# Gate and branch products of a hybrid retention and attention block, computed transposed

### What does this kernel compute?

```python
p_ret = (silu(g_pre) * yn) @ w_br_ret           # yn: normalised retention output, 512 x 1024
p_diff = on @ w_br_diff                         # on: normalised differential attention output, 512 x 1024
mix = (sigmoid(u @ w_gr) * p_ret + sigmoid(u @ w_gd) * p_diff) @ w_out
x = x + ga_a * rmsnorm(mix)
f = modulate(rmsnorm(x), sh_f, sc_f)
x = x + ga_f * rmsnorm(peer_ffn(f))             # 128 of 16384 experts for each token: 512 x 128 rows gathered
```

### What does the change do?

Gate and branch products now have 128 weight columns as the stationary operand and all 512 tokens as the moving one, so that a piece has 2 chunks of 24 matmuls and the result has channels on the partitions. The four diff-branch pieces go first, then the four of retention. The branch inputs are turned inside gate chunks 6, 7, 10 and 11, and the copies and splits behind them are placed to suit. VectorE's last addition writes mT, and the turn of the sum and its copies are gone. The row vectors (`row_half`) are made inside the retention chunks. The load of x1 waits for the diff chunks, and the second half of w_out is loaded in two parts.

```diff
-    branch_raw = [ks(region_y[:, b * GW:(b + 1) * GW]) for b in range(2)]
     TW = KT * T
-    branch_hi = [ks(half_of("z_hi", "region_u", 0, TW)[:, :]), ks(half_of("on_hi", "wring", 0, TW)[:, :])]
-    branch_lo = [ks(half_of("z_lo", "region_z", 0, TW)[:, :]), ks(half_of("on_lo", "region_ab", TW, TW)[:, :])]
+    branch_hi = [ks(half_of("on_hi", "region_o", 0, TW)[:, :]), ks(half_of("z_hi", "region_ab", 0, TW)[:, :])]
+    branch_lo = [ks(half_of("on_lo", "tables", 0, TW)[:, :]), ks(half_of("z_lo", "region_ab", TW, TW)[:, :])]
+    turned = [ks(tables[:, 0:TW]), ks(region_y[:, TW:2 * TW])]
...
-    gate = work[:, :].rearrange("p (n t c) -> p n t c", n=4, t=NT)
+    gate = work[:, :].rearrange("p (g t) -> p g t", g=2 * KT)
...
-                sp.wait_ge(s("branch_turned"), NT)
+                sp.wait_ge(s("gate_split"), 7 + n)
             else:
                 sp.wait_ge(s("br_split"), n - 1)
-            load(branch_raw[n % 2], packed(w_branch, n), f"br_w_{n % 2}")
+            load(gate_raw[n % 2], packed(w_branch, n), f"br_w_{n % 2}")
+        sp.wait_ge(s("br_proj"), KT)
         load(x1, x_v, "ld_x2")
-        for b in range(2):
-            sp.wait_ge(s("br_proj"), 4 * (7 + b))
-            load(WC[b], packed(w_out, b), f"out_w_{b}")
+        sp.wait_ge(s("br_proj"), 14)
+        load(WC[0], packed(w_out, 0), "out_w_0")
+        sp.wait_ge(s("br_proj"), 16)
+        for k, name in ((0, "out_w_1"), (KT // 2, "out_w_1_end")):
+            load(WC[1][:, k:k + KT // 2, :], packed(w_out, 1)[:, k:k + KT // 2, :], name)
...
+        def chunk_product(out_ap, c, hi, lo, src, first=0, end=KT, between=None):
+
+            cols = slice(c * P, (c + 1) * P)
+            for k in range(first, end):
+                pe.matmul(out_ap, hi[:, k, cols], src[0][:, k, 0:T], start=(k == 0), stop=False)
+                pe.matmul(out_ap, hi[:, k, cols], src[1][:, k, 0:T], start=False, stop=False)
+                last = pe.matmul(out_ap, lo[:, k, cols], src[0][:, k, 0:T], start=False, stop=(k == KT - 1))
+                if between is not None and k == KT // 2 - 1:
+                    between()
             return last
...
-        def gate_first(t):
+        def gate_first(c, half):
 
             pe.wait_ge(s("gate_split"), 1)
             pe.wait_ge(s("d_row"), 2 * DH + 1)
             pe.wait_ge(s("d_tfree"), 6 * DH + 2)
-            slot_product(ps[:, 6 + t // 2, (t % 2) * G1:(t % 2 + 1) * G1], t, 0).then_inc(s("g_proj"), 1)
+            last = chunk_product(ps[:, 6 + c, :], c, slots[0][2], slots[0][1], (u_hi, u_lo),
+                                 half * KT // 2, (half + 1) * KT // 2)
+            if half == 1:
+                last.then_inc(s("g_proj"), 1)
...
-        def gate_piece(n, b, between=None, hi=None):
-            pe.wait_ge(s("gate_split"), n + 1)
-            for t in range(NT):
-                if hi is None:
-                    pe.wait_ge(s("g_free"), 4 * n + t + 1)
-                    slot_product(ps[:, t, 0:G1], t, b).then_inc(s("g_proj"), 1)
-                else:
-                    pe.wait_ge(s("g_free"), 4)
-                    product3(ps[:, t, 0:G1], t, lambda k: hi[:, k, :], lambda k: slots[b][1][:, k, :])\
-                        .then_inc(s("g_proj"), 1)
-                if between is not None:
-                    between(2 * t)
-                    between(2 * t + 1)
-
         def row_half(n):
 
             if n >= 2:
@@ -665,44 +666,41 @@
 
         def turn_branch(n):
 
-            t, src = n % NT, (y_sb if n < NT else o_sb)
+            t, src = n % NT, (o_sb if n < NT else y_sb)
             pe.wait_ge(s("branch_normed"), n + 1)
             if n >= 2:
                 pe.wait_ge(s("branch_copied"), n - 1)
             elif n == 1:
-                pe.wait_ge(s("row_copied"), 8)
+                pe.wait_ge(s("g_free"), 4 + 2)
             for k in range(KT):
                 last = pe.transpose(ps[:, 4 + 2 * (n % 2) + k // 4, (k % 4) * P:(k % 4 + 1) * P],
                                     src[:, t, k * P:(k + 1) * P], ident)
             last.then_inc(s("branch_turned"), 1)
 
-        gate_piece(1, 1, hi=gate1_hi)
-        with pe.Fori(1, 3) as i:
-            for b in range(2):
-                gate_piece(2 * i + b, b)
-        gate_piece(6, 0, row_half)
-        gate_piece(7, 1, turn_branch)
-
-        pe.wait_ge(s("branch_copied"), 2 * NT)
-        pe.wait_ge(s("g_free"), 32 + 4)
-        with pe.Fori(0, 2) as n:
-            for c in range(2):
-                for b in range(2):
-                    pe.wait_ge(s("br_split"), 4 * n + 2 * c + b + 1)
-                    for t in range(NT):
-                        if c == 0:
-                            pe.wait_ge(s("branch_split"), NT * b + t + 1)
-                        pe.wait_ge(s("br_free"), 16 * n + 8 * c + 4 * b + t + 1)
-                        slot_product(ps[:, 4 * b + t, 0:G1], t, b, (branch_hi[b], branch_lo[b])).then_inc(s("br_proj"), 1)
-
-        for t in range(NT):
-            pe.wait_ge(s("m_ready"), 3 * NT + t + 1)
-            if t >= 2:
-                pe.wait_ge(s("m_copied"), t - 1)
-            for k in range(KT):
-                last = pe.transpose(ps[:, 2 * (t % 2) + k // 4, (k % 4) * P:(k % 4 + 1) * P],
-                                    gate[:, k // 4, t, (k % 4) * P:(k % 4 + 1) * P], ident)
-            last.then_inc(s("m_turned"), 1)
+        TURNS = {6: 0, 7: 2, 10: 4, 11: 6}
+        for g in range(2, 2 * KT):
+            n, c = g // 2, g % 2
+            if c == 0:
+                pe.wait_ge(s("gate_split"), n + 1)
+            pe.wait_ge(s("g_free"), max(4, g + 1))
+            turns = TURNS.get(g)
+            chunk_product(ps[:, g % 4, :], c, gate1_hi if n == 1 else slots[n % 2][2], slots[n % 2][1], (u_hi, u_lo),
+                          between=None if turns is None else lambda: turn_branch(turns)).then_inc(s("g_proj"), 1)
+            if turns is not None:
+                turn_branch(turns + 1)
+
+        for i in range(2 * KT):
+            n, c, of = i // 2, i % 2, i // KT
+            if c == 0:
+                pe.wait_ge(s("br_split"), n + 1)
+            if i % KT == 0:
+                pe.wait_ge(s("branch_split"), NT * (of + 1))
+            if i < 4:
+                pe.wait_ge(s("g_free"), 4 + 2 * KT - 3 + i)
+            else:
+                pe.wait_ge(s("br_free"), i - 3)
+            chunk_product(ps[:, i % 4, :], c, slots[n % 2][2], slots[n % 2][1], (branch_hi[of], branch_lo[of]),
+                          between=None if of == 0 else lambda: row_half(i - KT)).then_inc(s("br_proj"), 1)
...
+                if i == 0:
+                    pe.wait_ge(s("m_ready"), k + 1)
+                elif i == 1 and k == KT // 2:
+                    pe.wait_ge(s("out_w_1_end"), 16)
...
-        pe.wait_ge(s("m_copied"), NT)
+        pe.wait_ge(s("branch_copied"), 2 * NT)
         mix(0)
         mix(1)
+        pe.wait_ge(s("row_copied"), 8)
...
+        def sigmoids(n):
+
+            for g in (2 * n, 2 * n + 1):
+                act.wait_ge(s("g_proj"), g + 1)
+                do(gate[:, g, :], ps[:, 6 + g if g < 2 else g % 4, :], ACT.Sigmoid).then_inc(s("g_free"), 1)
...
+        def branch_tiles_hi(of):
+
+            act.wait_ge(s("branch_turned"), NT * (of + 1))
+            for n in range(NT * of, NT * of + NT):
+                tile = slice(n % NT * P, (n % NT + 1) * P)
+                act.wait_ge(s("branch_copied"), n + 1)
+                do(branch_hi[of][:, :, tile], turned[of][:, :, tile]).then_inc(s("branch_hi"), 1)
+
+        sigmoids(0)
         gate_hi(2, 0)
         act.wait_ge(s("q_sq"), 1)
         do(rmsq[:, 0:16], mv.rearrange("p (n j) -> p n j", j=2)[:, :, 1], ACT.Sqrt, bias=eps_t).then_inc(s("br_rms"), 1)
         do(rmsq[:, 16:48], ssq[:, 16:48], ACT.Sqrt, scale=1.0 / P, bias=eps_t).then_inc(s("br_rms"), 1)
-        sigmoids(1, 0, 1)
-        gate_hi(3, 1)
-        with act.Fori(1, 3) as i:
-            for b in range(2):
-                sigmoids(2 * i + b, i, b)
-                gate_hi(2 * i + b + 2, b)
-        sigmoids(6, 3, 0, row_half)
-        def branch_w_hi(n):
-
-            b = n % 2
-            act.wait_ge(s(f"br_w_{b}"), 8 * (n - b) + 16)
-            if n < 2:
-                act.wait_ge(s("g_proj"), 4 * (7 + b))
+        for n in range(1, 8):
+            sigmoids(n)
+            if n < 6:
+                gate_hi(n + 2, n % 2)
             else:
-                act.wait_ge(s("br_proj"), 4 * (n - 1))
-            do(slots[b][2], branch_raw[b]).then_inc(s("br_hi"), 1)
-
-        sigmoids(7, 3, 1, lambda n: branch_w_hi(0) if n == 4 else None)
-
-        for n in range(2 * NT):
-            b, tile = n // NT, slice(n % NT * P, (n % NT + 1) * P)
-            act.wait_ge(s("branch_copied"), n + 1)
-            do(branch_hi[b][:, :, tile], (zT, onT)[b][:, :, tile]).then_inc(s("branch_hi"), 1)
-            if n == 1:
-                branch_w_hi(1)
-        for n in range(2, 8):
+                branch_w_hi(n - 6)
+            if n in (3, 5):
```

(101 more changed lines are left out.)

### What does the profiler show before the change?

The page is one execution under the profiler, slowest core; times in us unless marked ns, Lnnn a source line. Parts: engine busy times, 40 slices in busy tenths (PEclk is TensorE's granted clock), DMA queues, the critical chain, the costliest instruction groups (busy, mean ns, idle before and its releaser), DMA issues.

```text
span 2268.1 us, 23904 instructions
## 1 busy us (share of the span) xinstructions
PE 1982.6 (87%) x8169; PEld 1227.1 (54%) x8169; DVE 1368.8 (60%) x3081; ACT 601.7 (27%) x1439; POOL 832.8 (37%) x586
## 2 busy tenths in 40 slices
PE   5999989999989899989988988887878887887777
PEld 3888878888879898544433333333333333333332
DVE  4422135455548442776877777767767767777766
ACT  4211123333333311332212122222121222221233
POOL 0422223113113231344544434434434444444452
PEclk8999999999989999999999998999999999998999
DMA  7111121221212123699999999999999999999997
GB/s 306 56 56 56 47 93 66 84 104 71 75 56 75 56 97 129 245 412 382 397 421 422 421 421 421 421 410 419 421 407 403 420 412 421 419 408 411 418 422 309
DMA packets 87892, 628.85 MB, mean 277 GB/s; under 512 B 9872, under 2 KB 11760, under 8 KB 13680
## 3 DMA queue, kind: packets, MB, share of 16 engines
q0 software_dynamic: 73728, 536.90, 57.4%
q1 hardware_dynamic: 14064, 90.71, 10.5%
HBM read 625.48 MB, written 2.10 MB: 277 GB/s over the span
## 4 chain that ended last, share of the span: by engine, by line
PE 50%; DMA 32%; DVE 12%; ACT 2%; issue 2%; DVEq 1%; SPq 0%; POOL 0%; ACTq 0%; POOLq 0%
PE ps L807 12%; DMA work<-in_peer_uv,wring 12%; DMA region_ab<-in_peer_uv,wring 9%; PE ps L439 8%; PE ps L441 8%; PE ps L440 8%; DMA wring<-in_peer_uv,wring 6%; PE ps L432 5%; DMA region_u<-in_peer_uv,wring 3%; PE ps L751 2%; PE ps L587 2%; DVE work L1571 1%; DVE region_ab L1571 1%; PE ps L783 1%; DMA region_u<-in_w_mod 1%
## 5 line engine op out<-in xcount | busy, mean ns | idle before, releaser
L1655 POOL DMA_INDIRECT work<-in_peer_uv,wring x188 | 221.7, 1179 | 326.3 <-PE ps L807 257.5
L1655 POOL DMA_INDIRECT region_ab<-in_peer_uv,wring x186 | 220.6, 1186 | 249.1 <-PE ps L807 231.6
L1571 DVE CUSTOM_DVE_ANT_0 work<-work,region_z 128x1024 f32<-128x1024 f32 x188 | 227.7, 1225 | 111.0 <-DMA work<-in_peer_uv,wring 104.2
L1571 DVE CUSTOM_DVE_ANT_0 region_ab<-region_ab,region_z 128x1024 f32<-128x1024 f32 x186 | 225.3, 1225 | 111.9 <-DMA region_ab<-in_peer_uv,wring 105.2
L807 PE MATMUL ps<-work,wring 128*128 128x512 f32 x380 | 195.2, 660 | 51.7 <-ACT wring L839 51.7
L839 ACT ACTIVATE wring<-wring 128x4 f32<-128x4 f32 (+3 forms) x163 | 33.8, 207 | 730.6 <-DVE wring L1571 730.3
L807 PE MATMUL ps<-region_ab,wring 128*128 128x512 f32 x364 | 185.8, 658 | 46.7 <-ACT wring L839 46.7
L807 PE MATMUL ps<-region_ab,tables 128*128 128x512 f32 x380 | 177.0, 607 | 21.1 <-ACT tables L839 21.1
L807 PE MATMUL ps<-work,tables 128*128 128x512 f32 x372 | 171.9, 603 | 25.8 <-ACT tables L839 25.7
L807 PEld LDWEIGHTS ps<-work,wring 128*128 128x128 f32 x380 | 77.9, 210 | 162.0 <-issue 123.4
L439 PE MATMUL ps<-w_slots,u_hi 128*128 128x256 f32 (+1 forms) x416 | 144.9, 348 | 17.1 <-DVE w_slots L1249 8.3
(11 more groups left out here) (255 smaller groups left out, 3976.4 us busy)
## 6 DMA issues: line engine op xcount, KB each, us to landing
region_z<-in_w_mod SPq DMA_DIRECT2D x16, 1024.0 KB, 4.9
wring<-in_w_ret SPq DMA_DIRECT2D x8, 1024.0 KB, 7.4
region_ab<-in_w_branch SPq DMA_DIRECT2D x8, 1024.0 KB, 4.8
wring<-in_w_q SPq DMA_DIRECT2D x8, 1024.0 KB, 9.3
region_z<-in_w_gate SPq DMA_DIRECT2D x7, 1024.0 KB, 4.8
wring<-in_w_diff SPq DMA_DIRECT2D x4, 1536.0 KB, 8.0
tables<-in_w_diff SPq DMA_DIRECT2D x4, 1536.0 KB, 7.9
wring<-in_w_mod SPq DMA_DIRECT2D x2, 2048.0 KB, 14.7
```

The lines of the kernel that those rows point to most:

```text
L1571: dve.tensor_tensor_reduce(rows, rows, f_sb[:, t, :], 1.0, 0.0, ALU.mult, ALU.add, dots[:, b, e:e + 1]).then_inc(s("dots_done"), 1)
L1655: pool.indirect_dma_start(out=slot[i % NSLOTS], out_offset=None, in_=peer_uv[:, :], in_offset=bass.IndirectOffsetOnAxis(ap=idxs[:, n % NT, ...
```

### How long did it take before?

| | |
|---|---|
| median of 3 runs | 2267.88 us (2266.96 to 2268.37) |
| profiled execution | 2269.87 us, span 2268.1 us |
| busy over the span | PE 1982.6 us (87%), DVE 1368.8, ACT 601.7, POOL 832.8 |
| mean granted TensorE clock | 0.955 |
| 720 to 760 us (gates) | PE busy 36.67 of 40 us, clock 0.96, DMA share 0.11 |
| 760 to 800 us (gates, then branches) | PE busy 36.40, clock 0.91, DMA share 0.29 |
| 800 to 840, 840 to 880 us (branches) | PE busy 40.00 and 40.00, clock 1.00, DMA share 0.23 and 0.34 |
| 750 to 760, 790 to 800 us | clock 0.83 and 0.71 |
| 960 to 1000 us (experts) | PE busy 34.35, clock 0.96, DMA share 1.00 |
| split of one weight piece | ACT 1915 ns, POOL 4689 ns |

### What did the forecast say?

TensorE was taken to bound the kernel where the change acts, busy 153 of 160 us between 720 and 880 us. Terms of 10.7 + 4.5 + 6 = 21 us less gave 2247 us, range 2237 to 2259.

### What happened to the run time?

Change in run time: -1.0%.

The kernel takes 2244.18 us, median of 4 runs (2241.07 to 2245.87), against 2267.42 us (2266.06 to 2268.37) in 4 runs of before: 23.2 us less, a ratio of 0.9896 with a 95% interval of 0.9879 to 0.9914. The profiled execution has a span of 2244.1 us, 24.0 less.

A forecast was written before the change was run, and what follows sets the result against it.

The forecast's parts named there:

- First term: Gates and branches: 1536 matmuls of 256 columns become 768 of 512, 184.3 us becoming 173.6, 10.7 us less.
- Second term: Between last branch product and output product: VectorE writes mT itself, so the merged product's turn goes; 4.5 us less.
- Third term: Gates and before branches: turning branch inputs inside gate pieces 3 and 5 removes most waits and low clock; 6 us less.
- The way to the other side: Weight splits and VectorE's copies fall behind; last 14 pieces each wait 2.5 us, 35 against 21: 2282 us; slower 0.04.

### Why was the prediction right, and where it missed?

In what follows the stage is the stretch from the first matmul of the second gate piece to the first of the output product. It took 210.7 us before and 189.7 after; this 21.1 us is nearly all of the measured 23.2.

**Cause.** Four parts of similar size, none of which is the gain by itself. They were undone in the new kernel, alone or together:
- Half as many matmuls, with 512 columns in place of 256. With the halves put back the stage took 6.3 us more.
- No turn of the merged product. With its transposes and copies put back the output product began 5.3 us later (stage 5.9 longer, time 2249.1 us).
- TensorE runs two gate pieces ahead of ScalarE instead of one, since a 512-wide chunk fills a PSUM bank which a 256-wide tile filled to a half. Held to one piece ahead again, on top of the other parts undone, TensorE waited 4.7 us for ScalarE and the stage took 6.3 us more (205.1 to 211.4).
- The early turns of the branch inputs. With all of them in the last two gate chunks the stage took 3.9 to 4.9 us more; of this the timed medians, which scatter by some 4 us, show 0 to 2.

With all four undone the stage takes 211.4 us against 210.7 before, and the kernel 2264.2 us. The late turns of the experiment are more bunched than those of before, and the row vectors, with a wait of 3.3 us before the change, stayed in the retention chunks; these two, the order of the branches and the moved loads were not tried apart; net, they come to less than 1 us of the stage.

**The sum.** 21 us were forecast, 2247 us; 2244.2 was measured, inside the range of 2237 to 2259. That it came so near is in part luck: of the stage's 21.1 us, 6.3 belong to the first term, forecast 10.7; 5.9 to the second, forecast 4.5; and the 8.9 that are left to the third, forecast 6. One term was 4.4 us too large, the others 1.4 and 2.9 too small.

**First term, 10.7 us for fewer matmuls: mis-sized.** The cadence estimated for 512 columns from those of 256 and 384 was 0.226 us and came out at 0.2286, so 768 matmuls take 175.6 us and TensorE saves 8.7, of which 8.2 fall into the stage, with 15 of the 16 weight pieces. Of these 6.3 shorten it, because up to gate chunk 11 VectorE's norms and copies, and once GpSimd's weight split, set the pace: the faster TensorE waits longer there (8.4 us of waits, 5.8 at half width). The prediction took all TensorE time as time on the path. The Trainium skill, in "TensorE: Matmul & The Clock Gate", section "Back-to-back issue gap", has 512 / 2.4 + 2.5 ns, some 216 ns, for one matmul after another in isolation; this trace has 228.6 ns with a weight load for each, and the measurement decides.

**Second term, 4.5 us for the turn of the merged product: right** in place and mechanism; it measured 5.3. The forecast kept a remainder for a wait on the last eighth of the sum, and no such wait came: the output product starts 0.23 us behind the last branch matmul.

**Third term, 6 us for waits, won by turning the inputs inside gate pieces 3 and 5: the step that failed.** The size held about, 8.9 us against 6. But with all these turns put back into the last two gate chunks the stage took only 3.9 to 4.9 us more. The 4.6 us wait in the gates, which the prediction laid to the same cure, went because PSUM gives TensorE another piece of room: it was a wait for the sigmoid that frees a bank, with ScalarE held up by VectorE's statistics until 693.75 us. It stayed away when the turns were put back, and came back, with 4.7 us, when the run ahead was shortened. Nor did most of the waiting go. The new waits on VectorE, which the prediction named as likely, did come, 3.9 and 2.3 us (none came for the output weights), and with one of 2.2 us on a weight split TensorE's waits of over 2 us fell only from 11.5 to 8.4 us. More came from the clock: what the 10 us windows at these waits lack of full clock sums to 7.9 us before (0.67, 0.83 and 0.71) and to 3.4 us after (0.88 and 0.78), a part of it while TensorE stood still. The 0.83 that the prediction counted stood behind the 3.3 us wait for the row vectors, which it had left out; the window of the 4.6 us wait had 0.67.

**The way to the other side**, weight splits falling behind the shorter pieces, did not happen: TensorE waited for a split once, 2.2 us in the gates, and never in the branches.

**Left open.** From the first gathered row to the end before took 1340.0 us in its one profile, the new kernel 1336.9, and the six with parts undone 1333.6 to 1337.7. So some 2 to 6 us may lie in the expert stage, which no run tried; the fully undone kernel, with the stage of before, is still faster than before (ratio 0.9974 to 0.9994).

### What carries over to other kernels?

When a faster engine meets a chain on another engine, its gain goes into the wait: here 8.2 us saved on TensorE in the stage were worth 6.3, as VectorE set the pace for a part of it. Look where a result's layout makes a later turn needless, and count the full distance between the two products, copies included. A result that fills whole PSUM banks also decides how far TensorE can run ahead of the engine that empties them, and a wait that goes takes the slow clock behind it along: here 4.7 us of waiting, with the clock at 0.67 around it, made 6.3 us of the stage.

### What did the runs show of the hardware?

A subtraction of GpSimd, the split of a weight piece, holds VectorE up. VectorE's and GpSimd's timelines of the new kernel:

```profile
705.50 5.62 DVE L1419 TENSOR_TENSOR region_ab<-region_ab,stat 128x1024 f32<-128x1024 f32 x1
711.19 1.23 DVE L1421 TENSOR_TENSOR region_ab<-region_ab,stat 128x1024 f32<-128x1024 f32 x1
```

```profile
704.90 5.13 POOL L1697 TENSOR_TENSOR w_slots<-region_z,w_slots 128x2048 fp32r<-128x2048 f32 x1 [0.41 <-ACT w_slots L842]
```

VectorE's two lines are a subtraction and a multiplication of the norm, of one shape. The second took 1.23 us alone; the first 5.62 us beside GpSimd's split, and it ended 1.1 us behind the split (711.12 and 710.03 us), as if it had waited for all of it. The instruction ahead of these two is held in the same way (700.00 us, 5.58 us long, beside the split from 699.11 to 704.50), and TensorE's 3.9 us wait in front of the turns goes back to this stretch of VectorE. The kernel before has such holds too: in the statistics that ScalarE waited for ahead of the 4.6 us wait (beside the split from 684.27 to 688.89), and directly in front of the 3.3 us wait, where an instruction that mostly takes 0.29 us took 3.91 beside the split from 746.66 to 751.16:

```profile
684.77 5.20 DVE L1396 TENSOR_TENSOR tables<-region_o 128x1024 f32<-128x1024 f32 x1
747.34 3.91 DVE L1431 TENSOR_SCALAR tables<-small_t,stat 128x128 f32<-128x128 f32 x1 [17.92 <-PE ps L663]
```

This is read from timelines; no run moved a split, so what the holds cost in all is not shown. The Trainium skill, in "GPSIMD Engine Reference", section "Key points", has GpSimd share its SBUF interfaces with VectorE, with contention for instructions of two SBUF inputs; the new kernel's trace agrees, with 5.62 - 1.23 = 4.4 us for one instruction.

The clock fell at or behind each of TensorE's waits of 3.3 to 9.9 us in the stage: to 0.88 and 0.78 in the two windows at and behind the 3.9 us of the new kernel, whose waits of 2.2 and 2.3 us left it at 1.00. With the turn of the sum put back, the same wait of 2.3 us had a window of 0.83 (740 to 750 us), so the length of the wait alone does not settle it. With the turns of the branch inputs all in the last two gate chunks TensorE waited 9.9 us (windows of that kernel):

```profile
760.00:770.00 10.00, 3.13 (x22) 2.59 (x21) 7.84 (x5) 6.18 (x6) 4.53 (x1) 0.92 0.07 10
770.00:780.00 10.00, 6.98 (x19) 5.60 (x20) 7.46 (x7) 0.00 (x0) 0.00 (x0) 0.57 0.23 95
780.00:790.00 10.00, 10.00 (x46) 8.27 (x45) 1.38 (x2) 1.92 (x1) 1.16 (x1) 1.00 0.01 2
```

The clock was 0.57 in the 10 us that the branches began in, and from there to the output product it took 97.1 us against 94.4 in the new kernel: 2.7 us more for the same matmuls.
